# Attention's reciprocals written 64 times side by side on VectorE and turned by one transpose, in place of two spreading matmuls

### What is the reference?

```python
s = q @ k.T * d ** -0.5 + bias          # 128 queries, 128 to 512 keys
p = softmax(s)                          # first layer's first half: a sink joins the sum
o = p @ v                               # per head 128 x 64
# second block: o = o * silu(gate)
# differential attention (first block, second layer) is a separate branch:
a = p0 - lam * p1
```

### Which lines change?

VectorE writes each reciprocal 64 times side by side, 64 columns for each of the two heads, into one of three new tiles RC; TensorE turns the tile with one 128x128 transpose. The differential jobs keep their small reciprocal. The tile's reuse needs a wait on the product of three jobs before.

```diff
+        RC = sb("RC", [P, 3, P])
...
                         if j.sink is not None:
                             link(dve.tensor_tensor(st[:, 4:6], st[:, 4:6], st[:, 8:10], ALU.add))
-                        ins = dve.reciprocal(st[:, 6:8], st[:, 4:6])
                         if not j.diff:
-                            ins.then_inc(sem("rc_done"), 1)
+                            if g >= 3:
+                                dve.wait_ge(sem("pv_done"), g - 2)
+
+                            dve.reciprocal(RC[:, g % 3, :].rearrange("p (r n) -> p r n", r=2),
+                                           st[:, 4:6, None].to_broadcast([P, 2, 64])).then_inc(sem("rc_done"), 1)
                         else:
-                            link(ins)
+                            link(dve.reciprocal(st[:, 6:8], st[:, 4:6]))
...
                             pe.wait_ge(sem("rc_done"), HL[g])
-                            for r in range(2):
-                                pe.matmul(ps[64 * r:64 * r + 64, 6 + g % 2, P:2 * P],
-                                          small[:, g % 4, 6 + r:7 + r].to_broadcast([P, 64]), ident,
-                                          start=True, stop=True)
+                            pe.transpose(ps[:, 6 + g % 2, P:2 * P], RC[:, g % 3, :], ident)
                             pe.wait_ge(sem("ev_a"), g + 1)
                             pe.wait_ge(sem("ev_v"), HL[g])
```

### Where does the old version spend its time?

How to read it: one execution, slowest core, us unless ns; L and a number is a source line. 1 busy time by engine, 2 the same in 40 slices (tenths; PEclk the granted TensorE clock), 3 DMA queues, 4 the chain that set the end, 5 groups by cost and what they waited for, 6 DMA issues and landing times. The chain is left out here.

```text
span 1509.4 us, 25478 instructions
## 1 busy us (share of the span) xinstructions
PE 1388.2 (92%) x9334; PEld 1185.3 (79%) x9334; DVE 986.8 (65%) x1799; ACT 659.7 (44%) x1399; POOL 208.4 (14%) x262
## 2 busy tenths in 40 slices
PE   6789899999999999979998899999999988899887
PEld 3457566778888888868895689999899958899757
DVE  0632775389598696988416565766654976756964
ACT  2412675252141422325227653555454565455563
POOL 2030011300000000022102320000210225010333
PEclk7789999999999999989999999999999989999988
DMA  7697000337668575754320046655465523445501
GB/s 281 236 278 272 20 2 29 126 124 263 226 215 285 185 275 174 258 179 140 96 87 15 25 123 203 194 183 185 141 221 161 168 84 100 158 155 161 180 11 43
DMA packets 67803, 236.19 MB, mean 156 GB/s; under 512 B 7296, under 2 KB 12416, under 8 KB 67456
## 3 DMA queue, kind: packets, MB, share of 16 engines
q1 hardware_dynamic: 67712, 234.98, 47.2%
HBM read 233.90 MB, written 1.05 MB: 156 GB/s over the span
## 5 line engine op out<-in xcount | busy, mean ns | idle before, releaser
L764 DVE TENSOR_TENSOR wlo<-raw,whi 128x1024 fp32r<-128x1024 f32 x286 | 360.9, 1264 | 228.4 <-ACT whi L496 224.0
L496 ACT ACTIVATE whi<-raw 128x1024 fp32r<-128x1024 f32 x286 | 301.8, 1055 | 273.4 <-PE ps L1287 267.8
L1285 PE MATMUL ps<-Hh,whi 128*128 128x512 f32 (+1 forms) x848 | 299.0, 353 | 16.6 <-DVE Hl L853 14.2
L1286 PE MATMUL ps<-Hl,whi 128*128 128x512 f32 (+1 forms) x848 | 296.2, 349 | 0.0
L1287 PE MATMUL ps<-Hh,wlo 128*128 128x512 f32 (+1 forms) x848 | 295.8, 349 | 0.0
L1285 PEld LDWEIGHTS ps<-Hh,whi 128*128 128x128 f32 x848 | 164.0, 193 | 44.4 <-issue 18.1
L1285 PE MATMUL ps<-Gh,whi 128*128 128x256 f32 x624 | 181.0, 290 | 8.9 <-POOL Gl L1203 4.2
L1287 PEld LDWEIGHTS ps<-Hh,wlo 128*128 128x128 f32 x848 | 163.6, 193 | 21.9
L1286 PEld LDWEIGHTS ps<-Hl,whi 128*128 128x128 f32 x848 | 164.0, 193 | 21.3
L1286 PE MATMUL ps<-Gl,whi 128*128 128x256 f32 x624 | 179.5, 288 | 0.0
L1287 PE MATMUL ps<-Gh,wlo 128*128 128x256 f32 x624 | 179.3, 287 | 0.0
(11 more groups left out here) (201 smaller groups left out, 2126.6 us busy)
## 6 DMA issues: line engine op xcount, KB each, us to landing
raw<-wall SPq DMA_DIRECT2D x286, 512.0 KB, 4.2
aring<-aall SPq DMA_DIRECT2D x144, 512.0 KB, 4.9
AL<-ali SPq DMA_DIRECT2D x14, 192.0 KB, 5.5
X<-xin SPq DMA_DIRECT2D x1, 2048.0 KB, 11.6
BI<-rpb SPq DMA_DIRECT2D x4, 512.0 KB, 13.1
cst<-const SPq DMA_DIRECT2D x1, 1216.0 KB, 11.9
out<-X SPq DMA_DIRECT2D x4, 256.0 KB, 2.6
par<-prm SPq DMA_DIRECT2D x1, 134.5 KB, 2.2
```

What stands on the lines that cost most here:

```text
L496: act.activation(whi[:, slot, :], raw[:, slot, :], ACT.Copy).then_inc(sem("w_hi"), 1)
L764: dve.tensor_tensor(wlo[:, slot, :], raw[:, slot, :], whi[:, slot, :].bitcast(F32), ALU.subtract)\
L1285: pe.matmul(o, a[0], b[0], start=first, stop=False)
L1286: pe.matmul(o, a[0], b[1], start=False, stop=False)
```

### How long did it take before?

| | |
|---|---|
| measured, 3 runs | 1511.4 us (1508.08 to 1513.12) |
| profiled execution | 1511.41 us, span 1509.4 us |
| PE busy | 1388.2 us (92%) |
| DVE busy | 986.8 us (65%) |
| ACT busy | 659.7 us (44%) |
| POOL busy | 208.4 us (14%) |
| DMA | 236.19 MB, mean 156 GB/s |
| attention jobs touched | 64 (32 near 157 to 247 us, 16 near 1235 us, 16 ending near 1471 us) |

### What was expected?

VectorE, nearly as full as TensorE in attention, was to pay 54 us of added work, partly hidden in idle time: floor 17, ceiling 54, taken as 35 us. Forecast 1546 us, 8 times in 10 between 1530 and 1563.

### Did it help?

New time over old: 1.0186, so slower.

The change made the kernel slower: 1539.14 us (median of 4 runs, 1538.52 to 1540.58) against 1511.74 us, a ratio of 1.0186 with a 95% interval of 1.0169 to 1.0204. The profiled execution took 1539.31 us, its span is 1537.5 us.

The account below looks back on a forecast made before the run.

Parts of the forecast that it names:

- the price of the wide reciprocal: VectorE, each job: writing 128 elements per lane takes 1000 ns in place of 156, at 6.7 ns per further element.
- TensorE's gain: TensorE, each job: one transpose replaces four matmuls, giving back 0.13 us, at most 8 us, only where TensorE sets the pace.
- the size of VectorE's added work: VectorE in attention: 0.85 us more per job, 54 us over 64 jobs, part of it going into idle time.
- my floor of 10: First layer's attention: least loss of about 10 us, if all VectorE idle time could be filled by 27 us added work.
- a floor of 7: Later attention stages: least loss of about 7 us; each gains 13.6 us of VectorE work and has 10 idle.
- it stands ahead of the eviction, so it is on the path: VectorE: the reciprocal precedes the transposed scores' eviction, for which TensorE's next transposes and product with V wait.
- The new wait: VectorE, before the reciprocal: the wait on the product three jobs back is already met and costs nothing.

### Why the forecast held, and where it was off

**Main cause.** VectorE's reciprocal costs by the element. Written 64 times over for each head, it took 943 ns per job in place of 156, in 64 jobs, on an engine that was already 68 to 77% busy in the attention stages, ahead of an eviction that TensorE waits for. The kernel went from 1511.74 to 1539.14 us. With a narrow reciprocal and a plain copy to 128 columns (227 ns), and the transpose kept, it took 1515.63 us against 1510.9 of the kernel before: the division of the repeated elements is all but 4.7 us of the 27.4 us lost.

**Right: the price of the wide reciprocal.** I drew a line through two sizes in the trace before, 2 elements at 156 ns and 24 at 303, and read 1000 ns for 128. It was 943, which is (943 - 156) / 126 = 6.2 ns per element against 6.7 on the line. A copy pays about one: in the first stage after the change, VectorE's copies of 256 and 512 columns took 365 and 628 ns.

```profile
L963 DVE COPY wk<-ps 128x512 f32<-128x512 f32 x16 | 10.0, 628 | 0.0
...
L963 DVE COPY wk<-ps 128x256 f32<-128x256 f32 x16 | 5.8, 365 | 0.6 <-PE ps L1431 0.6
```

The Trainium skill, page "Vector Engine (DVE) Microarchitecture Reference", section 5.2 "Measured stream behaviour on trn2", gives 1.04 ns per column for the built-in one- and two-source operations, on 32-bit integer streams. The copies here agree with it (263 ns for 256 columns more). By that figure the wide reciprocal would take 156 + 126 x 1.04 = 287 ns, an estimate, and the change would cost little; the trace, with 943, sides against it for this operation. The page "VectorE: DVE Perf Modes" of the Trainium skill, in "First, the fixed hardware budget", says that the reciprocal is an iterated divide, which agrees with a rate of six times the copy's.

**Right in sign, near in size per job: TensorE's gain.** I took 0.13 us per job, 8 us at the very most, from one transpose's price against that of the four spreading records. From the start of the transposes of the exponentials to the start of the product with V, the timelines show 0.83 us before and 0.66 after, 0.17 us less: 0.07 between the transpose's start and the product's, and 0.10 ahead of them. The transposes alone, with VectorE as it was and the division left out, gave a kernel of 1507.31 us against 1510.9 (ratio 0.9964), a gain of 3.6 to 5.4 us. Behind the wide reciprocal this gain turned into a loss: with the old spreading matmuls put back there, the kernel took 1532.77 us, 6.4 us less than with the transpose. The first layer's attention was 2.7 us longer by it, and the two stages of the second block, where the clock came back up, 9.7 us shorter.

**Off: the size of VectorE's added work.** I put the loss at 35 us: 54 us of added work, of which some 19 would go into VectorE's idle time. The reciprocals grew by 0.79 us per job, 50 us over 64 jobs, but VectorE's busy time grew by only 41.4 us. In the first layer's attention the reciprocals' records grew by 25.1 us and busy time by 20.2: the other records of VectorE were 2.3 us shorter in all (a copy of 512 columns 628 ns in place of 689), and records overlapped at their ends by 2.6 us more. That stage grew by 9.8 us, close to my floor of 10 for it. In the second block, with the clock held up by two idle transposes per job, the two stages grew by 9.9 us together, against a floor of 7. So without the clock's part some 20 of 42 us showed and 22 went into idle time, near the 19 that I took; what was too large was the 54.

**Missed: TensorE's clock.** The prediction has no word of it. Where the clock did not fall, the same wide reciprocal gave 1532.77 us (old spreading matmuls) and 1534.2 us (two more transposes per job in the second block), at the low edge of my range of 1530 to 1563. In the second block's attention the granted clock stood at 1.00 in the middle of a stage before (3.6 of 4 us of TensorE busy). After, with TensorE waiting on VectorE and doing less per job, it rose later in the last stage, about 21 us into it in place of 14, and then went up and down between 0.50 and 1.00; the two stages showed 0.75 and 0.67 in place of 0.87 and 0.83. That is a second cost of the same cause. With two useless transposes added per job there, and nothing else, the clock came back to 0.89 and 0.88, the two stages shrank by 7.8 us, and the kernel took 1534.2 us in place of 1539.14: 5 us by the kernel's time, 6 by the old matmuls, 8 by the stages. Outside the three stages the trace with the added transposes was 3.0 us longer than that of the change, and no run tells why. Where VectorE kept its narrow reciprocal the same transpose per job cost no clock (0.87 and 0.90). VectorE's 20 us and these 8 are one set of stage lengths, split by one run; their sum says nothing more than the measured 27.5. What in the added work holds the clock up is not shown: with the old matmuls TensorE was busy for 2.83 of 4 us in a window at 1.00, less than the 3.27 us of the change's window at 1.00 just before the clock fell. And with the old matmuls added on top of the transpose it rose as late as with the change, and the kernel took 1541.21 us.

So 1539 us lies well inside the range in part by luck: VectorE's added work was taken 12 us too large, and the clock's 5 to 8 us were not in the sum.

**Half right: "it stands ahead of the eviction, so it is on the path".** TensorE's waits for that eviction in the first layer's attention rose from 5.1 to 16.9 us in all. With the wide reciprocal moved behind the eviction and the final product they were 10.5 us, and the kernel took 1528.03 us. The place was worth 11 us, a part of it through the clock (0.84 and 0.84 in the two later stages), the amount the other 17.

**The new wait** on the product three jobs back cost nothing that the runs show: of VectorE's idle time just before the 64 wide reciprocals only 0.6 us is put down to another engine, and that is ScalarE, and the wait was still there in the kernel of 1515.63 us.

### What carries over to other kernels?

Reckon a VectorE operation by the element and by its kind: do the expensive function on the few distinct values and copy the result wide. When an engine beside TensorE gets more work, look too whether TensorE's granted clock falls; the stage then loses twice, and the profile's mean clock (0.955 to 0.943 here) hides it, so read the stage in short windows. Measure a saving on TensorE from the start of the work ahead of it to the start of the work behind it: a pause can move from one side of the changed instruction to the other.

### What did the runs show of the hardware that was not expected?

- Added TensorE work can make a kernel faster: two useless transposes per job in the second block's attention took it from 1539.14 to 1534.2 us, and its two stages from 97.7 to 89.9 us. The granted clock rose there from 0.75 and 0.67 to 0.89 and 0.88.
- With transposes added the clock stayed up: it was 1.00 in each window of the last stage from 1462 to 1490 us. The Trainium skill, page "TensorE: Matmul & The Clock Gate", "Part 4: PE-mode transpose", says that the full rate does not engage for transpose mode; by that, adding them should have left the clock as low as the change did. This run speaks against it, in a mix with other matmuls, and the measurement decides.
- The pair of spreading matmuls, added in the same place in their stead, did not do the same: the clock stayed at 0.50 for the first 22 us of the last stage and at 1.00 behind that, and the kernel took 1541.21 us. Why it rose late stays open, as it does for the change itself (about 21 us).
- A copy of 2 values to 128 columns took 227 ns, a reciprocal of the same shape 943.
